# Hybrid mLSTM and sparse-attention decoder layer: last stores issued by the sync engine, another order of sums, first mixing operands over two queues

## The chip, the cores and the metric

The kernel runs on one core of one Trainium2 chip. The metric is the device time of one execution in microseconds, as the median of the runs.

## The reference, cut to what matters

One layer of a decoder for 2048 prompt rows and 32 sample rows (8 sequences of 4), width 1024, float32. Cut to the steps that the change touches:

```python
xn = rmsnorm(x, norm_pre)
parts = split_cols(xn @ w_in)                       # 9296 columns
ya, state = mlstm_branch(parts, ...)                # 4 heads, decay matrix from the gates, chunk by chunk
yb = attend(q, k, v, iq, iw, ik) * silu(b_z)        # indexer scores, top 256 keys, softmax over them
merged = sigmoid(g_a) * (ya @ w_a_proj) + sigmoid(g_b) * (yb @ w_b_proj)
x = x + rmsnorm(merged @ w_out, norm_post)
x = x + (pe @ w_ple) * sigmoid(x @ w_ple_gate)
# returned too: new keys, values, index keys, C_prompt, n_prompt, m_prompt, ... of both groups
```

## The kernel before

The kernel is a row of phases that pass their results through scratch tensors in DRAM: the column-major projections (tiles of 128 columns over five groups of 416 rows), the row-major projections with the indexer and the top-k, the prompt's mixing (mLSTM chunks of 128 rows between the heads of the attention), the sample's memory, and the output. Each phase is a block of one program per engine. At its end the phase frees its semaphores and all engines meet in a barrier, and only then does the next block begin. Scratch tensors that one phase stores and the next loads are guarded by semaphores that outlive the phase (`turned_stored`, `mixed_stored`). In the mixing, the sync engine loads for each block `i` three operands with one semaphore for all: queries and keys (`aqk`), values (`av`) and the decay row repeated over the partitions (`gb`). TensorE's first product M1 needs only `aqk`, GpSimd adds the causal mask to `gb`, ScalarE turns that into the decay matrix, and M3 needs it and `av`. The output phase makes its two big products by Winograd's scheme on 2x2 blocks, so that seven products replace eight; GpSimd forms the sums of the left operand (`out_sums`) and those of the second weight (`tg`).

Of the kernel before, what the change touches and what calls it, by code (L numbers as in the profile page):

```python
# [15 lines left out]
P = 128  # L16
D = 1024
# [49 lines left out]
def phase_semaphores(nc, ctx, phase, adopted=()):  # L67

    taken = list(adopted)

    def free():
        nc.clear_and_free_semaphores(taken)
        nc.all_engine_barrier()  # L73
    ctx.callback(free)

    def sem(name):
        taken.append(nc.alloc_semaphore(f"{phase}_{name}"))
        return taken[-1]
    return sem
# [40 lines left out]
def transposed_projection_phase(nc, c, d):  # L120

    with ExitStack() as ctx:
# [58 lines left out]
        pair_stored, last_stored = [[nc.alloc_semaphore(f"turned_{n}_stored{p}") for p in range(2)] for n in ("pair", "last")]  # L181
        c["turned_stored"] = pair_stored + last_stored
        m_stored = sem("m_stored")
# [24 lines left out]
        def conv_tiles(eng, body):  # L208

            for p in range(2):  # L210
                body(0, p, True, False)
            with eng.Fori(1, NP_CONV) as j:
                for p in range(2):
                    body(j, p, True, True)

        def plain_tiles(eng, body, lo, hi):
# [6 lines left out]
        def _(sp):  # L223
# [72 lines left out]
            sp.wait_ge(ik_moved, 32)  # L296
            sp.wait_ge(ahead, 32)

        @block.gpsimd
        def _(pool):  # L300
# [42 lines left out]
            for x in range(ITEMS):  # L343
                gp, i = divmod(x, len(later))
                tile = later[i][0]
                o, e0, e1 = out[x % 2], extra[0], extra[1]
                sums = ((), ((1, o[:, 0, :]),), ((0, e0),), ((2, o[:, 1, :]),), ((1, o[:, 3, :]), (3, o[:, 2, :])),
                        ((1, e1),), ((2, e0),))
                k = 7 * x
                for m in range(1, 7):  # L350
                    pool.wait_ge(group_out, product_count(x, m))
                    for slot, term in sums[m]:
                        if k:
                            pool.wait_ge(added, k)
                        nc.gpsimd.tensor_tensor(o[:, slot, :], o[:, slot, :], term, ALU.add).then_inc(added, 1)
                        k += 1
                if x + 1 < ITEMS:
                    weight_sums(x + 1)
                pool.wait_ge(added, k)
                pool.dma_start(d["qt"][tile:tile + 2, :, 2 * GW * gp:2 * GW * (gp + 1)].rearrange("t p s -> p t s"),  # L360
                               o.rearrange("p (t g) s -> p t (g s)", t=2)).then_inc(pair_stored[x % 2], 16)
                pool.dma_start(d["qt"][tile + gp, :, 4 * GW:5 * GW], last[x % 2]).then_inc(last_stored[x % 2], 16)
            for p in range(2):
# [397 lines left out]
def row_projection_and_topk_phase(nc, c, d):  # L761
# [7 lines left out]
    with ExitStack() as ctx:  # L769
        sb = lambda name, shape, dt=F32: ctx.enter_context(nc.sbuf_tensor(name, shape, dt))  # L770
        turned_stored = c["turned_stored"]
        sem = phase_semaphores(nc, ctx, "row_projection_and_topk", turned_stored)
        iq = [sb(f"iq{p}", [P, 4, P]) for p in range(2)]
# [177 lines left out]
        def _(act):  # L951
            def load_iq(t):
                b = blocks[t]
                if t >= 2:
                    act.wait_ge(idx_mm, pieces_before(t - 1))
                act.dma_start(iq[t % 2][:, :, :], d["qt"][T_IQ:T_ALL, :, b * P:(b + 1) * P].rearrange("t p q -> p t q")
                              ).then_inc(iq_loaded[t % 2], 16)
            for done in turned_stored:
                act.wait_ge(done, 16 * len(turned_pairs()))
            load_iq(0)  # L960
# [144 lines left out]
        def _(dve):  # L1105
            for done in turned_stored:
                dve.wait_ge(done, 16 * len(turned_pairs()))
            nc.vector.tensor_scalar(iws[:, :, :], c["sm"][:, 0:NB, ID + 4:SMALL_END], float(IH) ** -0.5, None, ALU.mult
# [126 lines left out]
def prompt_mixing_phase(nc, c, d, first, load_first, inputs, load_inputs, load_memory, early):  # L1235
# [5 lines left out]
    with ExitStack() as ctx:  # L1241
# [56 lines left out]
        par_loaded, sg_loaded, constant = sem("par_loaded"), sem("sample_gates_loaded"), sem("constant")  # L1298
        m_loaded, a_loaded = [sem(f"m_loaded{p}") for p in range(2)], [sem(f"a_loaded{p}") for p in range(2)]
        slot_mm, slot_free = sem("slot_mm"), [sem(f"slot_free{x}") for x in range(2)]  # L1300
# [16 lines left out]
        last_t, last_out, last_stored = sem("last_t"), sem("last_out"), nc.alloc_semaphore("prompt_state_stored")  # L1317
        c["mixed_stored"] = [(ya_stored, 16 * NB), (oT_stored[0], 16 * NB), (oT_stored[1], 16 * NB), (last_stored, 32)]
        SCALE = float(HD) ** -0.5
# [15 lines left out]
        def after_bank(eng, key):  # L1335

            n = bank_no[key]
            eng.wait_ge(bank_free[n % 2], n // 2 + 1)

        block = ctx.enter_context(nc.Block())  # L1340

        @block.sync
        def _(sp):
            def load_m(i):
                p, rows = i % 2, slice(i * P, (i + 1) * P)
                if i >= 2:
                    after_slot(sp, ("M4", i - 2, 1))
                    sp.wait_ge(dmat_ready, i - 1)
                for dst, src in ((aqk[p][:, :, :, :], d["qt"][0:8, :, rows].rearrange("(a t) p q -> p a t q", a=2)),
                                 (av[p][:, :, 0:DV], d["r"][rows, 0:D].rearrange("q (h e) -> q h e", h=AH)),  # L1350
                                 (gb[p][:, :, :], d["g_scr"][0:1, :, rows].to_broadcast([P, AH, P]))):
                    sp.dma_start(dst, src).then_inc(m_loaded[p], 16)

            def load_a(i):
# [3 lines left out]
                for dst, src in ((bq[p][:, :, :], d["qt"][T_BQ:T_BK, :, rows].rearrange("t p q -> p t q")),  # L1358
                                 (mk[p][:, 0:(i + 1) * P], d["mask"][i, :, 0:(i + 1) * P])):
                    sp.dma_start(dst, src).then_inc(a_loaded[p], 16)  # L1360
            sp.dma_start(c["par"][:, :, :, :].rearrange("p x n h -> p (x n h)"), d["par"]).then_inc(par_loaded, 16)
            load_m(0)
# [27 lines left out]
            load_memory(sp)  # L1390
            sp.wait_ge(sg_loaded, 32)

        @block.gpsimd
        def _(pool):
# [13 lines left out]
            def mask_decay(i):  # L1408
                p = i % 2
                pool.wait_ge(m_loaded[p], 48 * (i // 2 + 1))  # L1410
                nc.gpsimd.tensor_tensor(gb[p][:, :, :], gb[p][:, :, :],
                                        c["future"][:, :].unsqueeze(1).to_broadcast([P, AH, P]), ALU.add).then_inc(gb_ready, 1)
# [20 lines left out]
            for e in events:  # L1433
                i, p = e[1], e[1] % 2
                if e[0] == "Q" and i + 1 < NB:
                    mask_decay(i + 1)
                elif e[0] in ("K", "V"):
                    j = i + (SR if e[0] == "V" else 0)
                    if j + KS - 1 < 2 * SR:
                        gather(j + KS - 1)  # L1440
                elif e[0] == "Y":
                    rows = slice(i * P, (i + 1) * P)
                    pool.wait_ge(ya_ready, 4 * (i + 1))
                    pool.dma_start(d["y"][rows, 0:D].rearrange("q (h e) -> q h e", h=AH), ya[:, :, :]).then_inc(ya_stored, 16)
                elif e[0] == "O":
                    n = 2 * i + e[2]
                    pool.wait_ge(oT_ready, n + 1)
                    pool.dma_start(d["ybt"][4 * e[2]:4 * e[2] + 4, :, i * P:(i + 1) * P].rearrange("t p q -> p t q"),  # L1448
                                   oT[n % 2][:, :, :]).then_inc(oT_stored[n % 2], 16)
                if e == ("U", 1):  # L1450
                    pool.wait_ge(v_out, 3)
                    pool.dma_start(d["ybt"][:, :, SEQ:ROWS].rearrange("t p s -> p t s"), soT).then_inc(soT_stored, 16)
            pool.wait_ge(last_out, 3)
            pool.dma_start(d["o_C_prompt"].rearrange("a b h (x q) e -> (a b q) h x e", q=P), cout[:, :, :, :]).then_inc(last_stored, 16)
            pool.dma_start(d["o_n_prompt"][0, 0], dmat[0:4, 0, 0:P]).then_inc(last_stored, 16)

        @block.tensor
        def _(pe):
# [40 lines left out]
            for e in events:  # L1499
# [79 lines left out]
                elif kind == "M1":  # L1579
                    pe.wait_ge(m_loaded[p], 48 * (i // 2 + 1))  # L1580
                    s = take_slot(e)
# [17 lines left out]
                elif kind == "M3":  # L1599
                    after_slot(pe, ("M1", i))  # L1600
                    for x in range(2):
                        s = take_slot((*e, x))
                        for y in range(2):
                            ins = mm(slot[:, s, 512 * y:512 * y + DV1], sd[:, 2 * x + y, :], av[p][:, 2 * x + y, :],
                                     start=True, stop=True)
                        ins.then_inc(slot_mm, 1)
# [38 lines left out]
        @block.scalar  # L1645
        def _(act):
            act.wait_ge(par_loaded, 16)
            for e in events:
# [1138 lines left out]
def output_phase(nc, c, d, first, early):  # L2787
# [5 lines left out]
    with ExitStack() as ctx:  # L2793
# [177 lines left out]
        def _(pool):  # L2971
# [20 lines left out]
            for kind, e, *_ in events:  # L2992
# [8 lines left out]
                elif kind == "unit":  # L3001
# [8 lines left out]
                    if e == UNITS - 3:  # L3010
                        out_sums(0)
            out_sums(1)
            w11, w12, w21, w22 = w_blocks(w2)
# [5 lines left out]
            pool.wait_ge(tg_step, 2)  # L3019
            nc.gpsimd.tensor_tensor(tg[:, 2, :, :], tg[:, 1, :, :], w21, ALU.subtract).then_inc(tg_step, 1)  # L3020

            def store(q):
# [463 lines left out]
```

## Time and profile before

| what | value |
|---|---|
| time, median of 3 runs | 4238.25 us (4236.95 to 4265.13) |
| profiled execution | time 4237.74 us, span 4236.2 us |
| TensorE matmul busy | 4029.1 us (95%) |
| VectorE, ScalarE, GpSimd busy | 65%, 33%, 32% |
| first matmul of the row-major projections | 832.71 us |
| first matmul of the mixing | 2324.07 us |
| first matmul of the sample's memory | 3202.75 us |
| last product of the two branches in the output phase | about 3743.8 us |

The span is the stretch that the hardware profiler recorded of one execution; the engines' shares are of it. Times of events are microseconds from its start. In the timeline a bracket at a line's end tells how long the engine had been idle before it and what released it; an engine's name with a q (PEq, SPq) is its sequencer, which issues transfers and passes barriers.

### The profile page before, as it was taken

How to read it: one execution, taken by the hardware profiler on the slowest of the kernel's cores; microseconds unless marked ns; L12 is line 12 of the kernel's file. 1: busy time of each engine (PE TensorE's matmuls, PEld its weight loads, DVE VectorE, ACT ScalarE, POOL GpSimd, SP SyncE). 2: the span in 40 equal slices, each digit the busy share in tenths (PEclk: the TensorE clock that was granted, in tenths of full speed). 3: DMA queues.
4: the chain of work that ended last, by engine and by line, in shares of the span. 5: the costliest groups of instructions: out<-in, count | busy, mean ns of one | idle time of the engine just before them, and what ended most of it. 6: DMA issues, size and time to landing. Idle time of an engine off the chain costs nothing. (4 is left out here: it accounts for less than half of the span.)

```text
span 4236.2 us, 38850 instructions
## 1 busy us (share of the span) xinstructions
PE 4029.1 (95%) x13646; PEld 2137.8 (50%) x13646; DVE 2736.3 (65%) x3657; ACT 1389.9 (33%) x2499; POOL 1375.3 (32%) x1256
## 2 busy tenths in 40 slices
PE   6899999899999999999998799899997999999999
PEld 4455555554445555544554565555553555544444
DVE  3579999739999999999994555455443222243333
ACT  3411211153343333333231665555552321111111
POOL 0000035432265555555553322122101333351211
PEclk9899999999999999999999999999997999999999
DMA  5312222321111111121112533232132654441111
GB/s 207 82 56 63 62 79 81 121 107 44 41 53 67 67 50 63 58 71 58 65 67 80 176 103 90 64 75 90 39 93 92 203 149 142 138 174 38 60 55 44
DMA packets 294574, 367.16 MB, mean 87 GB/s; under 512 B 43044, under 2 KB 244664, under 8 KB 291691
## 3 DMA queue, kind: packets, MB, share of 16 engines
q1 hardware_dynamic: 253742, 248.07, 18.8%
q0 software_dynamic: 21728, 95.93, 6.1%
q10 hardware_dynamic: 18912, 20.72, 1.7%
q8 instruction: 107, 1.75, 0.2%
q14 instruction: 85, 0.69, 0.1%
HBM read 235.11 MB, written 128.23 MB: 86 GB/s over the span
## 5 line engine op out<-in xcount | busy, mean ns | idle before, releaser
L1127 DVE MAX8 best<-score 128x8 f32<-128x2048 f32 (+13 forms) x448 | 639.6, 1428 | 90.8 <-POOL score L1094 75.9
L1129 DVE MATCH_REPLACE8 score<-best,score 128x2048 f32<-128x2048 f32 (+13 forms) x448 | 631.1, 1409 | 0.0
L372 PE MATMUL pg<-xnT,wt 128*128 128x416 f32 x800 | 284.4, 518 | 7.7 <-ACT kT L541 7.7
L1483 PE MATMUL mix_slot<-mix_kT,mix_bq 128*128 128x512 f32 (+3 forms) x640 | 271.1, 539 | 4.8 <-DVE mix_mx L1756 4.1
L1055 POOL TENSOR_TENSOR kT<-kT 128x416 f32<-128x416 f32 x160 | 170.9, 1068 | 280.5 <-ACT kT L1015 276.8
L1520 PE MATMUL mix_po<-mix_probT,mix_v 128*128 128x512 f32 x544 | 240.5, 595 | 1.5 <-ACT mix_probT L1632 1.2
L3066 PE MATMUL out_u<-early,out_w 128*128 128x416 f32 x640 | 231.0, 518 | 7.5 <-PEq L73 7.5
L947 PE MATMUL pr<-xnT,w_row 128*128 128x416 f32 x640 | 235.2, 514 | 0.0
L3066 PE MATMUL out_u<-out_yT,out_w 128*128 128x416 f32 x640 | 224.3, 512 | 0.0
L372 PEld LDWEIGHTS pg<-xnT,wt 128*128 128x128 f32 x800 | 153.7, 193 | 137.0 <-issue 137.0
L1756 DVE CUSTOM_DVE_ANT_0 early<-mix_slot,mix_mk 128x1024 f32<-128x1024 f32 (+7 forms) x86 | 84.9, 987 | 209.6 <-PE mix_pg L1492 138.3
L1632 ACT COPY mix_probT<-mix_pg 128x512 f32<-128x512 f32 (+3 forms) x320 | 154.5, 527 | 158.9 <-PE mix_pg L1492 151.1
L1087 POOL TENSOR_TENSOR score<-score,relu 128x512 f32<-128x512 f32 (+3 forms) x114 | 129.6, 1137 | 207.9 <-ACT relu L977 206.9
L977 ACT ACTIVATE relu<-relu,iws 128x512 f32<-128x512 f32 (+3 forms) x304 | 186.6, 660 | 5.0
L947 PE MATMUL pr<-t,w_row 128*128 128x416 f32 x480 | 180.3, 519 | 4.8 <-issue 4.8
L1015 ACT COPY kT<-pr 128x416 f32<-128x416 f32 x160 | 81.0, 506 | 287.3 <-PE pr L947 287.3
L3066 PEld LDWEIGHTS out_u<-early,out_w 128*128 128x128 f32 x640 | 121.2, 192 | 106.2 <-issue 106.0
L947 PEld LDWEIGHTS pr<-xnT,w_row 128*128 128x128 f32 x640 | 120.4, 190 | 105.7 <-issue 97.7
L3066 PEld LDWEIGHTS out_u<-out_yT,out_w 128*128 128x128 f32 x640 | 121.6, 190 | 101.9 <-issue 101.9
L1448 POOL DMA_DIRECT2D ybt_scr<-mix_oT x32 | 25.3, 792 | 447.2 <-ACT mix_oT L1665 425.2
L1520 PEld LDWEIGHTS mix_po<-mix_probT,mix_v 128*128 128x128 f32 x544 | 102.3, 190 | 125.4 <-issue 123.4
L972 ACT ACTIVATE relu<-pi 128x1024 f32<-128x1024 f32 (+3 forms) x152 | 139.5, 918 | 76.9 <-PE pi L894 63.8
(586 smaller groups left out, 7500.3 us busy)
## 6 DMA issues: line engine op xcount, KB each, us to landing
gt_scr<-kT SPq DMA_DIRECT2D x40, 832.0 KB, 3.6
out_gm<-gt_scr ACTq DMA_DIRECT2D x80, 208.0 KB, 2.7
w0a<-in_w_in SPq DMA_DIRECT2D x12, 1024.0 KB, 5.0
wt<-in_w_in SPq DMA_DIRECT2D x22, 512.0 KB, 4.0
w_row<-in_w_in SPq DMA_DIRECT2D x10, 1024.0 KB
qt_scr<-kT POOLq DMA_DIRECT2D x8, 1040.0 KB, 4.2
qt_scr<-u POOLq DMA_DIRECT2D x10, 832.0 KB, 4.0
gt_scr<-kT SPq DMA_DIRECT2D x20, 416.0 KB
```

What stands on the lines that cost most here:

```text
L372: ins = nc.tensor.matmul(pg[0:m, g, 0:GW], w[:, k, 0:m], c["xnT"][:, k, g * GW:(g + 1) * GW], start=k == 0, stop=k == KT - 1)
L947: ins = nc.tensor.matmul(pr[:, b, 0:GW], lhs, rhs, start=k == 0, stop=k == 3)
L972: nc.scalar.activation(relu[piece % 2][:, :, 0:width], pi[:, piece % 2, :, 0:width], ACT.Relu, scale=float(ID) ** -0.5).then_inc(relu_step, 1)
L977: nc.scalar.activation(rl, rl, ACT.Copy, scale=iws[:, blocks[t], 2 * h2 + e:2 * h2 + e + 1]).then_inc(relu_ready, 1)
L1055: nc.gpsimd.tensor_tensor(o[:, slot, :], o[:, slot, :], term, ALU.add).then_inc(added, 1)
L1087: nc.gpsimd.tensor_tensor(dst, dst, rl[0], ALU.add).then_inc(head_step, 1)
L1127: nc.vector.max(best[:, :], sc).then_inc(top_step, 1)
L1129: nc.vector.match_replace(sc, best[:, :], sc, TAKEN).then_inc(top_step, 1)
L1483: ins = mm(slot[:, s, a:a + m], bq[p][:, hd, :], kT[:, hd // 4, lo + a:lo + a + m], start=True, stop=True)
L1520: ins = mm(po[:, :], v[:, t, kv * HD:(kv + 1) * HD], probT[:, t, :, :], start=t == 0, stop=t == i)
L1632: nc.scalar.copy(probT[:, t0:t1, hd % 4, :], pg[:, n % 2, 0:(t1 - t0) * P].rearrange("p (t q) -> p t q", q=P)).then_inc(bank_free[n % 2], 1)
L3066: ins = nc.tensor.matmul(U[e % 4 // 2][:, e % 2, 0:GW], w[:, k, m * P:(m + 1) * P], yT[branch][:, k, :], start=k == 0, stop=k == KT - 1)
```

## The change

The last pair of column-major tiles, the last attention output of the mixing and the prompt's state are stored by the sync engine, with semaphores of their own; for block 0 of the mixing the decay row and the gate parameters are loaded by ScalarE's queue; the three operands get a semaphore each, and `av` is loaded last; in the output phase the sums of the gate weight come ahead of the second `out_sums`.

```diff
```

## Rows read from the trace of the kernel before

**Rows 1.** Timeline at two phase ends: start, duration, engine, line, operation, [idle before <-releaser].

```profile
826.29 0.56 POOL L362 DMA_DIRECT2D qt_scr<-gi  x1
...
832.71 0.66 PE L911 MATMUL pr<-ident,kT 128*128 128x128 f32 x2 [8.33 <-PEq L73]
...
3202.75 1.08 PE L2661 MATMUL sm_pc<-ident,sm_C 128*128 128x128 f32 x4 [9.04 <-PEq L73]
```

**Rows 2.** Timeline at the start of the mixing.

```profile
2310.16 0.36 SPq L877 DMA_DIRECT2D gt_scr<-kT  x1
2311.81 0.34 SPq L1361 DMA_DIRECT2D par<-par_scr  x1
...
2324.07 2.04 PE L1583 MATMUL mix_slot<-sm_C 128*128 128x128 f32 x8 [14.48 <-DMA sm_C<-g_scr]
```

**Rows 3.** Timeline of the output phase, between its first and second row pair.

```profile
3775.44 3.67 PE L3076 MATMUL out_u<-out_tw,early 128*128 128x512 f32 x8 [1.92 <-POOL early L2980]
...
3796.46 3.34 PE L3125 MATMUL out_u<-ident,out_x 128*128 128x128 f32 x16 [7.05 <-DVE out_x L3338]
```

More of the change, by code:

```diff
@@ L181, in transposed_projection_phase @@
         pair_stored, last_stored = [[nc.alloc_semaphore(f"turned_{n}_stored{p}") for p in range(2)] for n in ("pair", "last")]
-        c["turned_stored"] = pair_stored + last_stored
+        end_stored = nc.alloc_semaphore("turned_end_stored")
+        c["turned_stored"] = [(done[p], 16 * (ITEMS // 2 - p)) for done in (pair_stored, last_stored) for p in range(2)] + [(end_stored, 32)]
         m_stored = sem("m_stored")
@@ L214, in conv_tiles, with store_pair @@
                     body(j, p, True, True)
+        def store_pair(eng, x):
+            gp, i = divmod(x, len(later))
+            tile = later[i][0]
+            done = (end_stored, end_stored) if x == ITEMS - 1 else (pair_stored[x % 2], last_stored[x % 2])
+            eng.dma_start(d["qt"][tile:tile + 2, :, 2 * GW * gp:2 * GW * (gp + 1)].rearrange("t p s -> p t s"),
+                          out[x % 2].rearrange("p (t g) s -> p t (g s)", t=2)).then_inc(done[0], 16)
+            eng.dma_start(d["qt"][tile + gp, :, 4 * GW:5 * GW], last[x % 2]).then_inc(done[1], 16)
         def plain_tiles(eng, body, lo, hi):
@@ L297, in _ @@
             sp.wait_ge(ahead, 32)
+            sp.wait_ge(added, 7 * ITEMS)
+            store_pair(sp, ITEMS - 1)
         @block.gpsimd
@@ L358, in _ @@
                     weight_sums(x + 1)
[L359 to L362, printed above, removed]
+                if x + 1 < ITEMS:
+                    pool.wait_ge(added, k)
+                    store_pair(pool, x)
             for p in range(2):
@@ L771, in row_projection_and_topk_phase @@
         turned_stored = c["turned_stored"]
-        sem = phase_semaphores(nc, ctx, "row_projection_and_topk", turned_stored)
+        sem = phase_semaphores(nc, ctx, "row_projection_and_topk", [done for done, _ in turned_stored])
         iq = [sb(f"iq{p}", [P, 4, P]) for p in range(2)]
@@ L957, in load_iq @@
                               ).then_inc(iq_loaded[t % 2], 16)
-            for done in turned_stored:
-                act.wait_ge(done, 16 * len(turned_pairs()))
+            for done, count in turned_stored:
+                act.wait_ge(done, count)
             load_iq(0)
@@ L1105, in _ @@
         def _(dve):
-            for done in turned_stored:
-                dve.wait_ge(done, 16 * len(turned_pairs()))
+            for done, count in turned_stored:
+                dve.wait_ge(done, count)
             nc.vector.tensor_scalar(iws[:, :, :], c["sm"][:, 0:NB, ID + 4:SMALL_END], float(IH) ** -0.5, None, ALU.mult
@@ L1298, in prompt_mixing_phase @@
         par_loaded, sg_loaded, constant = sem("par_loaded"), sem("sample_gates_loaded"), sem("constant")
-        m_loaded, a_loaded = [sem(f"m_loaded{p}") for p in range(2)], [sem(f"a_loaded{p}") for p in range(2)]
+        qk_loaded, v_loaded, g_loaded, a_loaded = ([sem(f"{n}_loaded{p}") for p in range(2)] for n in ("memory_qk", "memory_v", "decay", "a"))
         slot_mm, slot_free = sem("slot_mm"), [sem(f"slot_free{x}") for x in range(2)]
@@ L1317, in prompt_mixing_phase @@
         last_t, last_out, last_stored = sem("last_t"), sem("last_out"), nc.alloc_semaphore("prompt_state_stored")
-        c["mixed_stored"] = [(ya_stored, 16 * NB), (oT_stored[0], 16 * NB), (oT_stored[1], 16 * NB), (last_stored, 32)]
+        c["mixed_stored"] = [(ya_stored, 16 * NB), (oT_stored[0], 16 * NB), (oT_stored[1], 16 * (NB - 1)), (last_stored, 48)]
         SCALE = float(HD) ** -0.5
@@ L1338, in after_bank, with load_decay, store_oT @@
             eng.wait_ge(bank_free[n % 2], n // 2 + 1)
+        def load_decay(eng, i):
+            rows = slice(i * P, (i + 1) * P)
+            eng.dma_start(gb[i % 2][:, :, :], d["g_scr"][0:1, :, rows].to_broadcast([P, AH, P])).then_inc(g_loaded[i % 2], 16)
+        def store_oT(eng, i, kv):
+            n = 2 * i + kv
+            eng.dma_start(d["ybt"][4 * kv:4 * kv + 4, :, i * P:(i + 1) * P].rearrange("t p q -> p t q"),
+                          oT[n % 2][:, :, :]).then_inc(last_stored if n == 2 * NB - 1 else oT_stored[n % 2], 16)
         block = ctx.enter_context(nc.Block())
@@ L1348, in load_m @@
                     sp.wait_ge(dmat_ready, i - 1)
[L1349 to L1352, printed above, removed]
+                sp.dma_start(aqk[p][:, :, :, :], d["qt"][0:8, :, rows].rearrange("(a t) p q -> p a t q", a=2)).then_inc(qk_loaded[p], 16)
+                if i:
+                    load_decay(sp, i)
+                sp.dma_start(av[p][:, :, 0:DV], d["r"][rows, 0:D].rearrange("q (h e) -> q h e", h=AH)).then_inc(v_loaded[p], 16)
             def load_a(i):
@@ L1360, in load_a @@
                     sp.dma_start(dst, src).then_inc(a_loaded[p], 16)
-            sp.dma_start(c["par"][:, :, :, :].rearrange("p x n h -> p (x n h)"), d["par"]).then_inc(par_loaded, 16)
             load_m(0)
@@ L1391, in _ @@
             sp.wait_ge(sg_loaded, 32)
+            sp.wait_ge(oT_ready, 2 * NB)
+            store_oT(sp, NB - 1, 1)
+            sp.wait_ge(last_out, 3)
+            sp.dma_start(d["o_C_prompt"].rearrange("a b h (x q) e -> (a b q) h x e", q=P), cout[:, :, :, :]).then_inc(last_stored, 16)
+            sp.dma_start(d["o_n_prompt"][0, 0], dmat[0:4, 0, 0:P]).then_inc(last_stored, 16)
         @block.gpsimd
@@ L1409, in mask_decay @@
                 p = i % 2
-                pool.wait_ge(m_loaded[p], 48 * (i // 2 + 1))
+                pool.wait_ge(g_loaded[p], 16 * (i // 2 + 1))
                 nc.gpsimd.tensor_tensor(gb[p][:, :, :], gb[p][:, :, :],
@@ L1444, in _ @@
                     pool.dma_start(d["y"][rows, 0:D].rearrange("q (h e) -> q h e", h=AH), ya[:, :, :]).then_inc(ya_stored, 16)
[L1445 to L1449, printed above, removed]
+                elif e[0] == "O" and 2 * i + e[2] + 1 < 2 * NB:
+                    pool.wait_ge(oT_ready, 2 * i + e[2] + 1)
+                    store_oT(pool, i, e[2])
                 if e == ("U", 1):
@@ L1452, in _ @@
                     pool.dma_start(d["ybt"][:, :, SEQ:ROWS].rearrange("t p s -> p t s"), soT).then_inc(soT_stored, 16)
-            pool.wait_ge(last_out, 3)
-            pool.dma_start(d["o_C_prompt"].rearrange("a b h (x q) e -> (a b q) h x e", q=P), cout[:, :, :, :]).then_inc(last_stored, 16)
-            pool.dma_start(d["o_n_prompt"][0, 0], dmat[0:4, 0, 0:P]).then_inc(last_stored, 16)
         @block.tensor
@@ L1579, in _ @@
                 elif kind == "M1":
-                    pe.wait_ge(m_loaded[p], 48 * (i // 2 + 1))
+                    pe.wait_ge(qk_loaded[p], 16 * (i // 2 + 1))
                     s = take_slot(e)
@@ L1600, in _ @@
                     after_slot(pe, ("M1", i))
+                    pe.wait_ge(v_loaded[p], 16 * (i // 2 + 1))
                     for x in range(2):
@@ L1646, in _ @@
         def _(act):
+            load_decay(act, 0)
+            act.dma_start(c["par"][:, :, :, :].rearrange("p x n h -> p (x n h)"), d["par"]).then_inc(par_loaded, 16)
             act.wait_ge(par_loaded, 16)
@@ L3011, in _ @@
                         out_sums(0)
-            out_sums(1)
             w11, w12, w21, w22 = w_blocks(w2)
@@ L3020, in _ @@
             nc.gpsimd.tensor_tensor(tg[:, 2, :, :], tg[:, 1, :, :], w21, ALU.subtract).then_inc(tg_step, 1)
+            out_sums(1)
             def store(q):
```

## The prediction

> TensorE bounds the kernel (95% busy), so only its few idle stretches can give time back. The change acts on four.
>
> Two phase ends. After GpSimd's last store issue (to 826.85 us) the next phase's first matmul comes at 832.71, and TensorE had stood idle for 8.33 us; the mixing's end shows 9.04 us [rows 1]. Where the sync engine issued last, the next phase began 1.3 us later (2310.52 to 2311.81) [rows 2]. So a phase end behind GpSimd's store costs about 5.8 us, one behind the sync engine's about 1.3 us. I expect 5 us back at 3202.75. At 832.71 the first index load must wait until the last store has landed, near 830 us by the 4.2 us that such stores take, and its matmuls already wait 2.3 us for that load, so 3.5 us back there.
>
> The mixing's start. TensorE waits 14.48 us, and the decay row lands last [rows 2]. The DMA engines run at about 300 GB/s until 2317 and then at 30 to 90 until the row is there: the repeated row is slow by itself. Started at 2311.8 on its own queue it should land near 2320; M1 runs ahead of it, and M3 comes about 6 us sooner.
>
> The output phase. TensorE waits 1.92 us for the second sums and 7.05 us for the residual [rows 3], which VectorE made slowly (5.5 us for one operation) while GpSimd made the weight sums, 20 us long. Now those begin when the weights land, near 3759, and the second sums end near 3783 instead of 3775: about 8 us more of the first wait, 7 us less of the second, a loss of 1 us.
>
> Sum: 5 + 3.5 + 6 - 1 = 13.5 us, so 4224.5 us.
>
> The strongest way to slower: the weight sums stretch against VectorE's work so that the second sums come 20 us late, and the first index load and the mixing's keys hold TensorE as long as before; then about 4246 us.
>
> Predicted time 4224.5 us, range 4215 to 4235. Faster by over 1%: 0.02; within 1%: 0.96; slower by over 1%: 0.02.

## The result and the profile after

The change in code, cut to the places that act on the time; `...` marks what is left out:

```diff
         # column-major phase: the last pair's store, on GpSimd up to now
+        def store_pair(eng, x):
+            done = (end_stored, end_stored) if x == ITEMS - 1 else (pair_stored[x % 2], last_stored[x % 2])
+            eng.dma_start(d["qt"][tile:tile + 2, ...], out[x % 2]...).then_inc(done[0], 16)
+            eng.dma_start(d["qt"][tile + gp, :, 4 * GW:5 * GW], last[x % 2]).then_inc(done[1], 16)
...
+            sp.wait_ge(added, 7 * ITEMS)
+            store_pair(sp, ITEMS - 1)
...
-                pool.wait_ge(added, k)
-                pool.dma_start(d["qt"][tile:tile + 2, ...], o...).then_inc(pair_stored[x % 2], 16)
-                pool.dma_start(d["qt"][tile + gp, :, 4 * GW:5 * GW], last[x % 2]).then_inc(last_stored[x % 2], 16)
+                if x + 1 < ITEMS:
+                    pool.wait_ge(added, k)
+                    store_pair(pool, x)
...
         # mixing: first operands
-                for dst, src in ((aqk[p], ...), (av[p], ...), (gb[p], ...)):
-                    sp.dma_start(dst, src).then_inc(m_loaded[p], 16)
+                sp.dma_start(aqk[p][:, :, :, :], d["qt"][0:8, :, rows]...).then_inc(qk_loaded[p], 16)
+                if i:
+                    load_decay(sp, i)
+                sp.dma_start(av[p][:, :, 0:DV], d["r"][rows, 0:D]...).then_inc(v_loaded[p], 16)
...
-            sp.dma_start(c["par"]..., d["par"]).then_inc(par_loaded, 16)
...
+            load_decay(act, 0)
+            act.dma_start(c["par"]..., d["par"]).then_inc(par_loaded, 16)
...
         # mixing: the end, moved from GpSimd to the sync engine
+            sp.wait_ge(oT_ready, 2 * NB)
+            store_oT(sp, NB - 1, 1)
+            sp.wait_ge(last_out, 3)
+            sp.dma_start(d["o_C_prompt"]..., cout[:, :, :, :]).then_inc(last_stored, 16)
+            sp.dma_start(d["o_n_prompt"][0, 0], dmat[0:4, 0, 0:P]).then_inc(last_stored, 16)
...
         # output phase, GpSimd
-            out_sums(1)
             w11, w12, w21, w22 = w_blocks(w2)
             pool.wait_ge(wg_loaded, 16)
...
+            out_sums(1)
```

| kernel | median | range, executions | mean granted clock |
|---|---|---|---|
| before | 4256.25 us | 4236.95 to 4265.13, 20 | 0.981 in the profiled one |
| changed | 4238.98 us | 4226.32 to 4263.06, 20 | 0.981 in the profiled one, 0.980 in the median |

The ratio is 0.9953, 95% interval 0.9942 to 0.9964: about 20 us faster (4256.25 x 0.0047). The median of before had stood at 4238.25 us from three executions, two of which were at the low end of what the kernel does; the twenty put it 18 us higher. The ratio, here and below, is not the quotient of the two medians: where the executions of a kernel fall into groups, the two can differ. The profiled executions hide the difference: their spans are 4236.2 and 4236.0 us.

The head of the page of the changed kernel, the rows for TensorE's busy share and its granted clock in 40 slices:

```profile
span 4236.0 us, 38850 instructions
...
PE   6899999999999999999998789899998999989999
...
PEclk9899999999999999999999899999998999999999
```

The timeline of the changed kernel at the two phase ends, where [rows 1] had 8.33 and 9.04 us:

```profile
824.42 0.46 SPq L224 DMA_DIRECT2D qt_scr<-gi  x1
...
827.70 0.66 PE L922 MATMUL pr<-ident,kT 128*128 128x128 f32 x2 [4.68 <-PEq L73]
...
828.16 6.03 PE L931 MATMUL pr<-w0a,xnT 128*128 128x256 f32 x16
...
3197.11 0.48 SPq L1417 DMA_DIRECT2D out_o_n_prompt<-mix_dmat  x1
...
3199.35 0.88 PE L2685 MATMUL sm_pc<-ident,sm_C 128*128 128x128 f32 x3 [3.94 <-PEq L73]
```

The next phase begins 1.6 us (3197.59 to 3199.16) and 2.8 us (824.88 to 827.66) after the sync engine's last issue, and no longer 5.8 us after GpSimd's.

The timeline of the changed kernel at the mixing's start, against [rows 2]:

```profile
2308.93 0.37 SPq L1371 DMA_DIRECT2D sm_C<-qt_scr  x1
...
2308.94 0.46 ACTq L1354 DMA_DIRECT2D sm_C<-g_scr  x1
...
2321.06 2.04 PE L1604 MATMUL mix_slot<-sm_C 128*128 128x128 f32 x8 [14.37 <-DMA sm_C<-qt_scr]
```

The wait is as long as before, but what ends it is another load: the queries and keys, issued together with the row. The same kernel between its first and second row pair in the output phase, against [rows 3]:

```profile
3779.71 6.57 PE L3100 MATMUL out_u<-out_tw,early 128*128 128x512 f32 x8 [9.52 <-POOL early L3004]
...
3798.59 1.06 PE L3149 MATMUL out_u<-ident,out_x 128*128 128x128 f32 x8 [1.13 <-DVE out_x L3362]
```

VectorE's operation on the residual there, in the kernel before beside one of GpSimd's sums, and in the changed kernel without them:

```profile
3779.84 4.50 POOL L3017 TENSOR_TENSOR out_tg<-out_w,out_tg 128x2048 f32<-128x2048 f32 x1
3779.95 5.48 DVE L3332 SCALAR_TENSOR_TENSOR out_o<-out_o,out_st,out_npost 128x1024 f32<-128x1024 f32 x1
...
3787.11 1.28 DVE L3356 SCALAR_TENSOR_TENSOR out_o<-out_o,out_st,out_npost 128x1024 f32<-128x1024 f32 x1
```

Both traces have the same 13646 matmuls in the same order, so the difference of their starting times can be followed. Minus means that the changed kernel is earlier:

| before's time | what lies before it | changed minus before |
|---|---|---|
| 822 us | | -1.4 us |
| 832.7 us | column-major phase's end | -5.0 us |
| 844 us | first matmuls after it | -2.6 us |
| 2308 us | | -2.9 us |
| 2400 us | mixing's start | -1.5 us |
| 3192 us | | +1.7 us |
| 3202.7 us | mixing's end | -3.4 us |
| 3772 us | | -3.3 us |
| 3800 us | second sums and residual | -0.2 us |

In this pair the pieces cancel. Yet over twenty executions each the changed kernel is 20 us faster, so what these two traces show of waits cannot be the whole cause.

### The profile page after: what moved, and what is told of

It is laid out like the page before. It is cut to its first block and busy times, and to the rows that moved or that the text cites. A ratio compares the mean times of both kernels' runs of the same rounds, so it can differ in the third digit from the quotient of the medians.

```text
span 4236.0 us, 38850 instructions
## 1 busy us (share of the span) xinstructions
PE 4035.4 (95%) x13646; PEld 2141.6 (51%) x13646; DVE 2726.7 (64%) x3657; ACT 1390.0 (33%) x2499; POOL 1368.6 (32%) x1251
```

## Experiments

In all of them the ratio is against the kernel before, run beside them on the same chip. The last column counts executions with a mean granted clock of 0.976 or less, and is read below.

| kernel | median, executions | ratio, 95% interval | clock 0.976 or less |
|---|---|---|---|
| both phase ends alone | 4234.15 us, 12 | 0.9951, 0.9936 to 0.9966 | 0 of 12 |
| mixing's loads alone | 4261.06 us, 12 | 1.0001, 0.9985 to 1.0017 | 10 of 12 |
| order of sums alone | 4261.15 us, 12 | 1.0005, 0.9986 to 1.0024 | 9 of 12 |
| changed, decay row behind the keys | 4228.37 us, 6 | 0.9939, 0.9915 to 0.9963 | 0 of 6 |
| mixing's end alone | 4236.05 us, 5 | 0.9944, 0.9922 to 0.9966 | 0 of 5 |
| before, 12 products in the idle time | 4251.92 us, 12 | 0.9996, 0.9976 to 1.0017 | 5 of 12 |
| changed, 7 products ahead | 4240.29 us, 12 | 0.9982, 0.9960 to 1.0003 | 3 of 12 |
| before, 5 products in the idle time | 4262.10 us, 12 | 1.0010, 0.9991 to 1.0029 | 9 of 12 |
| before, 14 products ahead | 4251.06 us, 12 | 0.9986, 0.9969 to 1.0003 | 0 of 12 |

The kernel before itself has 57 of 75 such executions beside these kernels, the changed one 1 of 20. Beside the first four kernels of the table the median of before was 4262.96 us, beside the next two 4258.85, beside the last three 4261.85.

**The three parts, each alone.** First the phase ends: both stores as in the diff, loads and sums of before.

> Only the last stores of the two phases move from GpSimd to the sync engine; loads and sums are as before. Theory A, the phase ends carry the gain: the idle time of TensorE falls from 8.3 to about 4.7 us and from 9.0 to about 3.9 us, and the kernel is 6 to 9 us faster, ratio near 0.998. Theory B, the clock adds to it: fewer or shorter stretches at the lower granted clock follow, and this part alone gives most of the 20 us that the whole change gives (ratio near 0.9955), with a mean granted clock above that of the other two parts. Theory C, the gain lies elsewhere: ratio 1.000.

Then the loads alone:

> Only the mixing's first operands are loaded over two queues with semaphores of their own. Theory A, the slow repeated row now runs beside the queries and keys and holds them up: TensorE's wait at the mixing's start stays 14 to 15 us, now ending with the queries and keys, and the ratio is within 0.0005 of 1. Theory C, the gain lies here after all by another order of the later loads: 5 us or more faster, ratio below 0.999.

And the sums alone:

> Only the sums of the gate weight come ahead of the second sums of the left operand. Theory A: TensorE's wait for those sums grows from 1.9 to about 9.5 us, its wait for the residual falls from 7.0 to about 1.1 us, other losses of 1 to 2 us come with the clock, and the kernel is 2 to 4 us slower, ratio 1.0005 to 1.001. Theory C, the order saves low clock later: faster by 3 us or more, ratio below 0.9993.

The phase ends give the whole gain, and the loads nothing: 1.0001, with a wait at the mixing's start of 13.6 us that the queries and keys end. For the sums the waits moved as foretold (9.6 and 1.1 us); in the trace they cost 2.9 us (25.3 us behind the kernel before ahead of them, 28.2 behind them), which lies inside the interval. By idle time alone the phase ends would have given 6 to 9 us; they gave 20. The traces tell why. The windows of the kernel with the loads alone, in the sample-memory phase (span, then busy time and instructions of each engine, granted clock, DMA share, GB/s):

```profile
3210.00:3227.00 17.00, 16.52 (x91) 8.05 (x92) 6.74 (x22) 5.50 (x21) 3.69 (x1) 0.70 0.23 82
3227.00:3240.00 13.00, 13.00 (x25) 3.49 (x25) 3.99 (x4) 4.55 (x7) 3.69 (x1) 0.50 0.06 9
3240.00:3260.00 20.00, 20.00 (x39) 5.32 (x37) 5.66 (x4) 2.79 (x8) 3.69 (x1) 0.50 0.27 91
3260.00:3280.00 20.00, 20.00 (x41) 5.73 (x40) 4.95 (x5) 2.98 (x8) 0.00 (x0) 0.50 0.17 52
3280.00:3300.00 20.00, 14.38 (x20) 3.80 (x18) 11.82 (x18) 8.43 (x17) 2.62 (x1) 0.50 0.32 98
```

Of the profiled execution of the kernel before:

```profile
3240.00:3260.00 20.00, 20.00 (x68) 6.82 (x68) 7.28 (x9) 6.01 (x16) 3.70 (x1) 1.00 0.31 93
3260.00:3300.00 40.00, 28.33 (x68) 13.43 (x68) 15.46 (x25) 13.57 (x22) 13.11 (x5) 0.74 0.75 239
```

And of the kernel with the phase ends alone:

```profile
3204.00:3250.00 46.00, 44.48 (x191) 16.66 (x190) 21.88 (x31) 16.80 (x47) 11.11 (x3) 1.00 0.25 75
```

With the loads alone TensorE is granted 0.50, the lower of its two levels (1.2 GHz), from 3226.6 to 3308.5 us, 82 us on end. For the first 62 of them it is busy without a break; the last 20 lie at the phase's end, where it idles for 2.7 and 7.5 us. Such a low end of 20.5 us the other kernels have too (3263.4 to 3283.9 in the profiled execution of before, 3250.9 to 3271.4 with the phase ends alone), so what sets the stretch apart is the low clock in the busy part. The kernel with the sums alone has the same stretch (3226.5 to 3308.4). With the phase ends alone the busy part has none: 1.00 (2.4 GHz). The stretch is dear: from the phase's first matmul to 3400 us of before's time the kernel with the loads alone fell 22.8 us behind the profiled execution of before (2.7 to 25.5), which has in that place a dip of 3.4 us and the low end, and is by its mean clock one of the few without the stretch. The kernel with the sums alone fell behind by as much (2.5 to 25.3). The mean granted clock tells the two kinds apart: the four profiled executions with 82 us have 0.973 to 0.976, the one with 41 us 0.978, the six without 0.980 to 0.984. That is what the table's last column counts. It is a reading of the mean alone: no execution of the kernel before with the stretch was profiled.

**The decay row behind the keys.** The changed kernel, and for block 0 too the sync engine issues the row behind the queries and keys:

```diff
-                if i:
-                    load_decay(sp, i)
+                load_decay(sp, i)
...
-            load_decay(act, 0)
```

> The changed kernel with one edit: the repeated decay row of block 0 is issued by the sync engine behind the queries and keys and not beside them. Theory A, the two queues share the DMA engines packet by packet: the queries and keys land as fast as in the kernel before, TensorE's first wait of the mixing falls from 14.4 to 7 to 10 us, a second wait for the decay matrix of some 5 us appears behind M1, and the kernel is within 3 us of the changed one, ratio against the kernel before 0.995 to 0.9955. Rival, the queries and keys are slow by themselves once they come first: the first wait stays at 14 us.

Its timeline at the mixing's start:

```profile
2309.39 0.37 SPq L1371 DMA_DIRECT2D sm_C<-qt_scr  x1
...
2309.81 0.58 SPq L1354 DMA_DIRECT2D sm_C<-g_scr  x1
...
2313.99 2.05 PE L1603 MATMUL mix_slot<-sm_C 128*128 128x128 f32 x8 [6.84 <-DMA sm_C<-qt_scr]
...
2323.24 2.08 PE L1616 MATMUL mix_slot<-mix_cT,sm_C 128*128 128x257 f32 x4 [4.73 <-DVE mix_sd L1848]
```

The keys are there 7 us sooner, as the theory of shared engines wants; the second wait, for the decay matrix, is there too. The DMA view of the changed kernel from 2311 to 2316 us, where the row (q10) and the keys (q1) are under way together:

```profile
q10 hardware_dynamic: 352, 0.18, 55.4%
q1 hardware_dynamic: 444, 0.23, 19.3%
```

Packets, MB, share of the engines' time. The two queues moved almost as many packets as each other, 796 in 5 us; in the kernel before, from 2314 to 2316 us, the queue alone moved 1081 in 2 us:

```profile
q1 hardware_dynamic: 1081, 0.64, 107.5%
```

The kernel's ratio, 0.9939, is not told apart from the changed kernel's 0.9953 by these runs.

**Which phase end, and is it TensorE's idle time?** The mixing's end alone, the column-major phase as before:

> Only the last stores of the mixing (last attention output and the prompt's state) move to the sync engine; the column-major phase ends as before. Theory B, the shorter idle stretch of TensorE at the mixing's end (9.0 to about 4 us) keeps its clock from the long low stretch of about 80 us that follows this phase end in the traces with the loads alone and the sums alone: nearly the whole gain is here, ratio 0.9950 to 0.9958. Rival, the two phase ends share the gain evenly: ratio 0.9972 to 0.998. If only the waits counted it would be 0.9988.

The ratio is 0.9944: the gain is at the mixing's end. (The column-major end alone was not run; these five executions leave room for a few microseconds there.) The profiled execution still had a low stretch, of 41 us (3217.6 to 3258.5), half of the other's.

Then TensorE was kept busy while GpSimd stores as before, with results that nobody reads:

```diff
             turn(pb[0:4, 0:P], cT[:, :, DV], c["ident"][:, :]).then_inc(last_t, 1)
+            pe.wait_ge(oT_ready, 2 * NB)
+            for _ in range(12):
+                mm(po[:, :], c["ident"][:, :], kT[:, 0, 0:512], start=True, stop=True)
```

> The kernel before with all its stores from GpSimd, and 12 further products of 128x512 on TensorE behind the mixing's last transposes, whose results nobody reads: about 5 us of work while GpSimd issues its stores and the engines meet. The phase end stays as long as before. Theory B, the clock follows TensorE's idle time: with about 4 us idle and not 9 the long low stretch stays away and the kernel is 10 to 20 us faster than before, ratio 0.995 to 0.9976, in spite of the extra work. Rival, the low stretch comes from the stores by GpSimd or from the later start, whatever TensorE does: ratio 1.000, and the stretch of about 80 us is there.

A product took 0.87 us and not 0.43, so the twelve ran for 10.46 us and put the phase's first matmul 5.6 us later:

```profile
3208.30 0.63 PE L2664 MATMUL sm_pc<-ident,sm_C 128*128 128x128 f32 x4 [1.53 <-PEq L73]
```

TensorE idled only 1.53 us, and the trace still has the stretch of 82 us (3226.8 to 3308.7). But 7 of the 12 executions went without it by their mean clock, and the phase start had moved too, so the kernel decides nothing alone. With 5 products the phase starts near its old place, at 3200.98 us:

> The kernel before with 5 further products of 128x512 (about 4.4 us) behind the mixing's last transposes, inside the idle time at the phase end: stores by GpSimd, phase start as before, TensorE's idle time about 4 us and not 9. Theory idle time: 10 to 20 us faster, ratio 0.995 to 0.9976. Theory start time: ratio 0.9990 to 1.0005, the stretch of 80 us is there in most executions.

Its timeline, and its windows further on:

```profile
3191.77 4.46 PE L1625 MATMUL mix_po<-mix_kT,ident 128*128 128x512 f32 x10
3200.98 1.09 PE L2664 MATMUL sm_pc<-ident,sm_C 128*128 128x128 f32 x4 [4.75 <-PEq L73]
```

```profile
3220.00:3240.00 20.00, 20.00 (x40) 5.28 (x39) 6.57 (x6) 5.85 (x10) 7.40 (x2) 0.50 0.18 58
3240.00:3260.00 20.00, 20.00 (x40) 5.58 (x38) 5.35 (x6) 2.61 (x7) 0.00 (x0) 0.50 0.13 40
3260.00:3280.00 20.00, 20.00 (x37) 6.03 (x36) 4.83 (x6) 3.77 (x10) 0.00 (x0) 0.50 0.18 52
```

TensorE idles 4.75 us and not 9, and the stretch of 82 us is there (3219.4 to 3301.4), the ratio is 1.0010. The theory of idle time foretold 0.995 to 0.9976. It falls, as far as halving the idle time can tell; that the stretch was there behind 1.53 us too speaks against the changed kernel's 3.94 us being the reason.

**Is it when the phase starts?** The changed kernel with 7 such products ahead of the mixing's last transposes, then the kernel before with 14:

```diff
             pe.wait_ge(v_out, 3)
+            for _ in range(7):      # 14 in the kernel before
+                mm(pb[:, :], c["ident"][:, :], kT[:, 0, 0:512], start=True, stop=True)
             for hh in range(AH):
```

> The changed kernel with 7 further products of 128x512 (about 6 us by the 0.87 us that one took in the filler run, results read by nobody) ahead of the mixing's last transposes, so that the sample-memory phase starts some 6 us later, near 3205 us, while TensorE's idle time at the phase end stays near 2.6 to 4 us. Theory idle time: only the 6 us are lost, ratio against the kernel before 0.9965 to 0.997. Theory start time: the stretch of 80 us is back in most executions, ratio 1.000 or more, the profile shows it near 3227 to 3308 us.

> The kernel before with 14 further products of 128x512 (about 12 us) ahead of the mixing's last transposes: idle time at the phase end as before, phase start 12 us later. Theory idle time: 12 us slower, ratio 1.0029. Theory start time: the length of the low stretch changes with the shift, so the time departs from that by 5 us or more to either side.

The kernel before with 12.2 us of added work, its first matmul of the sample memory and the windows behind it:

```profile
3218.68 0.66 PE L2663 MATMUL sm_pc<-ident,sm_C 128*128 128x128 f32 x2 [9.05 <-PEq L73]
```

```profile
3217.00:3235.00 18.00, 15.50 (x70) 6.90 (x70) 5.19 (x36) 5.50 (x21) 5.45 (x6) 0.51 0.42 143
3235.00:3276.00 41.00, 40.25 (x145) 14.08 (x145) 20.33 (x29) 13.13 (x30) 7.40 (x2) 0.96 0.24 73
```

GpSimd's stores and 9.05 us of idle time are all there, and the stretch is not, in the trace and by the clock in none of 12 executions (0.980 to 0.983). With more work in it the kernel is not 12 us slower (ratio 1.0029) but at 0.9986, interval 0.9969 to 1.0003, and its median is 10.8 us below that of the kernel before beside it (4261.85). So GpSimd's stores and the idle time are not enough to bring the stretch. Whether it is the later start that takes it away, or the dense work ahead of the phase end, this edit does not tell apart.

The start time alone is not the whole rule either. The changed kernel with 7 products started the phase at 3205.97 us:

```profile
3205.97 1.09 PE L2687 MATMUL sm_pc<-ident,sm_C 128*128 128x128 f32 x4 [3.94 <-PEq L73]
```

That is where the kernel with the loads alone starts it (3205.44), but 9 of 12 executions went without the stretch, against 2 of 12 there. Its ratio, 0.9982, lies between the two forecasts and its interval touches both; its median, 4240.29 us, is 21.6 us below before's, as the larger group of executions is the fast one.

## Why the prediction was right in direction and wrong in time

The prediction was 4224.5 us, 4215 to 4235; measured were 4238.98 us, 17 us faster than the 4256.25 us of before by the medians and 20 us by the ratio, where 13.5 us had been forecast. The main cause of the gain is that the last stores at the mixing's end moved from GpSimd to the sync engine: with it alone the ratio was 0.9944 (0.9922 to 0.9966), with both phase ends 0.9951, while the mixing's first loads alone gave 1.0001 and the order of the sums alone 1.0005. Of the 20 us about 5 are time that TensorE no longer idles there; the greater part is a granted clock that in most executions no longer falls to 1.2 GHz for some 80 us in the phase behind it. In the traces with the loads alone and with the sums alone, which store from GpSimd as before, that stretch cost 22.8 us each. For the kernel before itself it is read from the mean clock: those two traces have 0.973, and 57 of 75 of its executions had 0.973 to 0.976.

- **The base, the step that put the time out of the range.** The sum of 13.5 us was taken off some 4238 us: the median of three executions was 4238.25 us, the trace's span 4236.2. Both came from the rare executions at a clock of 0.981. In most the kernel before has 0.973 to 0.976 and takes 4255 to 4267 us. Taken off the 4256.25 us of twenty executions, the same 13.5 us would have given 4242.75. A trace that agrees with a median of three proves nothing on the spread: the third of the three, 4265.13 us, had shown it.
- **The step that no clock hangs on the waits.** The sum priced waits alone and put the clock at nothing, without a reason. In the pair of traces the waits and their consequences come to 0.2 us less and the clock is the same, 0.981; over the executions the clock rose from 0.973 to 0.976 in most to 0.978 to 0.984 in 19 of 20. Between those levels lie 26 us (4264 us at 0.973, 4238 us at 0.981, both of the kernel before).
- **5 us at the mixing's end: right.** TensorE's idle time fell from 9.04 to 3.94 us, and the work behind it came 5.1 us sooner. GpSimd's stores cost the phase end 5.8 us, the sync engine's 1.6 here and 2.8 at the other end, where 1.3 had been taken.
- **3.5 us at the column-major phase's end: 1.2 us.** The first matmul did come 3.7 us sooner against the work ahead of it, but more of the work behind it then ran at the low clock: the first 16 products took 6.03 us, where before they took 5.30, and the first four of the indexer 2.08 and not 1.13. At 844 us 1.2 us were left.
- **6 us at the mixing's start: nothing.** The first product there needs the queries and keys, and a later one the decay row, 2 KB read from DRAM for each of 128 partitions. The step said that the slow repeated row on a queue of its own would leave the queries and keys alone. It did not: the wait was 14.37 us after 14.48, and the keys ended it. With both under way the queues moved 444 and 352 packets in 5 us, where one alone had moved 1081 in 2 us, so the fast load went at the slow one's pace. With the row put behind the keys on the same queue the first wait fell to 6.84 us. Further on the mixing lost 1.4 us up to 2400 us and 3.2 us up to its end, with 51 us at the low clock in the mixing where the trace of before has 41. The Trainium skill says in "DMA: Bandwidth & Descriptors", section "Queues, rings and completion order", that each DMA engine takes turns between the queues that have work for it, packet by packet. The near equal counts agree with it, and the step had left it out.
- **1 us lost in the output phase: 3.2 us.** The mechanism was right: with the gate weight's sums first, the second sums of the left operand ended at 3779.6 us, TensorE waited 9.52 us for them and 1.13 for the residual (1.92 and 7.05 before), and VectorE's operation that had taken 5.48 us beside GpSimd's sums took 1.28 without them. The Trainium skill's "SBUF — State Buffer", section "Summary: rules for kernel authors", has the later of the two blocked until the first is done, where VectorE has two inputs in SBUF while GpSimd reads there. The trace agrees: the slow operation began 0.1 us behind a sum of GpSimd of 4.50 us and ended 1.1 us behind that sum's end. The term was short mainly by what the clock took: the two waits together grew by 1.7 us, and the first eight products after the longer one ran 6.57 us and not 3.67.

What lies between the store and the clock is only half known. TensorE's idle time does not explain it: with GpSimd's stores left as they were and five more products for TensorE while it waits at the mixing's end, it idled 4.75 us and not 9, and the stretch and the time stayed (ratio 1.0010). With twelve more it idled only 1.53 us, and the trace still had the stretch. What TensorE does ahead of the phase end, or when the next phase starts, matters: 12 us of products that nobody needs, put ahead of the mixing's end in the kernel before, took the stretch away in all 12 executions, with GpSimd's stores and the idle time as before, and the median fell by 10.8 us in spite of them. But the start time alone does not decide, since at the same start near 3206 us, in their traces, the kernel with the loads alone had the stretch in 10 of 12 executions by the mean clock and the changed kernel, with seven products ahead of the mixing's end, in 3 of 12. Why moving the store keeps the clock up stays open. The Trainium skill says in "TensorE: Matmul & The Clock Gate", section "What's actually happening", that the gate counts on its own time and does not begin anew with a kernel; that products put ahead of the phase change the outcome agrees with that. It also puts the low level down to an idle engine and has activity release it. In this stretch TensorE was busy without a break for 62 us, 20.0 of 20.0 us in each of three windows, at 0.50; here the measurement decides.

## What to carry to other kernels

Before a change of under one per cent is priced, take the spread of the kernel before and its granted clock from many executions: a trace from the good end has no row of the cost that most executions pay. Issue a phase's last store from the sync engine rather than from GpSimd; here that was 3 to 4 us for each phase end. A slow transfer that is moved to another queue is not out of the way of a fast one: if the fast one is needed first, put the slow one behind it; here its wait fell from 14.37 to 6.84 us, though the kernel's time (ratio 0.9939 against 0.9953) does not tell the two apart.

## What the runs showed of the hardware that was not expected

- TensorE was granted 1.2 GHz for 82 us, and for the first 62 of them it worked without a break, in the profiled executions of four kernels, always some 18 to 21 us behind the phase's first matmul; in the profiled ones of before and of the changed kernel the dip there was 3.4 us, with the mixing's end alone 41. In all of them the clock was low again for about 20 us at the phase's end, where TensorE idles.
- Added work made a kernel faster: 14 products of 12.2 us in all, and the median fell from 4261.85 to 4251.06 us.
- A row of 2 KB repeated over 128 partitions is slow by itself: in the kernel before the DMA engines moved 373 packets, 0.19 MB, from 2318 to 2322 us, where the queue had moved 0.64 MB in 2 us, and beside another load it took that load down to its pace: 444 packets of the other in 5 us beside 352 of the row's.
